# Columns of the modulation pieces: one batch, or one piece at a time between the projections

### What does this kernel compute?

```python
c_act = jax.nn.silu(c)
for l in range(DEPTH):
    mod = c_act @ w_ada[l] + b_ada[l]                       # 1024 x 6144
    sh1, sc1, g1, sh2, sc2, g2 = [m[:, None, :] for m in jnp.split(mod, 6, axis=-1)]
    u = x * (1.0 + sc1) + sh1
    y = hybrid_mixer(u, w_in[l], w_out[l], ...)             # mLSTM | conv | diff-attention | GLA
    x = layer_norm(ALPHA * x + (1.0 + g1) * y, ln1_g[l], ln1_b[l])
    u = x * (1.0 + sc2) + sh2
    y = moe(u, router_w, router_bias, w_gate[l], w_up[l], w_down[l])
    x = layer_norm(ALPHA * x + (1.0 + g2) * y, ln2_g[l], ln2_b[l])
```

### Which lines change?

The five `ada_columns` of pieces 4 to 8, made in a row between the second half's scores and the projection CB, are taken apart: piece 4 goes ahead of the projection GV1, piece 5 behind the first half's values, piece 6 ahead of CB, piece 7 behind it, and piece 8 joins 9 and 10 ahead of the output product, in bank 6. The signal that the second set of columns is ready comes behind piece 7. VectorE reads 16 columns from bank 2 and 16 from bank 6, where it was 20 and 12, and weighs piece 10 ahead of the first of these reads, where it was behind it.

```diff
                 y_turn(1, m_o, 2)
                 project(GV0)
                 diff_turn(0)
+
+                def columns_of(*ks):
+                    for k in ks:
+                        pe.wait_ge(A["ada_used"], weighed(k))
+                        last = ada_columns(k, *((2, 4 * (k - 4)) if k < 8 else (6, 4 * (k - 8))))
+                    return last
+
+                pe.wait_ge(A["yT_act"], 1)
+                columns_of(4)
                 project(GV1)
                 diff_values(0)
+                columns_of(5)
                 diff_scores(1)
-
-                pe.wait_ge(A["yT_act"], 1)
-                for k in range(4, 9):
-                    pe.wait_ge(A["ada_used"], weighed(k))
-                    last = ada_columns(k, 2, 4 * (k - 4))
-                last.then_inc(A["mod_mm"], 1)
+                columns_of(6)
                 project(CB)
+                columns_of(7).then_inc(A["mod_mm"], 1)
                 diff_turn(1)
                 diff_values(1)
@@
                 last.then_inc(A["grow_mm"], 1)
 
-                for k in (9, 10):
-                    pe.wait_ge(A["ada_used"], weighed(k))
-                    ada_columns(k, 6, 4 * (k - 9))
+                columns_of(8, 9, 10)
@@
                 out_product(0, range(DC - PR))
 
-                pe.wait_ge(A["ada_used"], weighed(11))
-                ada_columns(11, 6, 8).then_inc(A["mod_mm"], 1)
+                columns_of(11).then_inc(A["mod_mm"], 1)
                 y_turn(3, g_r, 4)
@@
                 dve.wait_ge(A["a_ready"], 4)
                 link(nc.vector.memset(g_att, 0.0))
 
+                weigh_ada(10)
                 dve.wait_ge(A["mod_mm"], 2)
-                more_mod(slice(2 * DC, 3 * DC + 12), PS[:, 2, 0:20])
-                weigh_ada(10)
+                more_mod(slice(2 * DC, 4 * DC), PS[:, 2, 0:16])
@@
                 dve.wait_ge(A["mod_mm"], 3)
-                more_mod(slice(3 * DC + 12, NMOD), PS[:, 6, 0:12])
+                more_mod(slice(4 * DC, NMOD), PS[:, 6, 0:16])
                 dve.wait_ge(A["mod_ready"], 3)
```

### What did one profiled run look like?

The page is one execution under the profiler, slowest core; times in us unless marked ns, Lnnn a source line. Parts: engine busy times, 40 slices in busy tenths (PEclk is TensorE's granted clock), DMA queues, the critical chain, the costliest instruction groups (busy, mean ns, idle before and its releaser), DMA issues.

```text
span 1045.7 us, 11477 instructions
## 1 busy us (share of the span) xinstructions
PE 978.7 (94%) x4564; PEld 744.0 (71%) x4564; DVE 799.4 (76%) x970; ACT 564.8 (54%) x575; POOL 3.7 (0%) x21
## 2 busy tenths in 40 slices
PE   5899999979999999999889999997999999999992
PEld 1647778457888878888646586854888888788871
DVE  1258888478888998988555587867798899899876
ACT  1314322366776777777333253225777777677752
POOL 1000000000000000000000000000000000000000
PEclk9999989999999999999999999999999999999996
DMA  9986862328999999999698596532599999999931
GB/s 338 387 313 246 311 237 87 121 84 280 392 356 340 356 365 337 385 396 362 248 349 319 205 334 242 184 121 80 164 381 369 336 349 375 338 363 393 386 125 41
DMA packets 131884, 297.88 MB, mean 285 GB/s; under 512 B 4465, under 2 KB 5105, under 8 KB 131825
## 3 DMA queue, kind: packets, MB, share of 16 engines
q1 hardware_dynamic: 130384, 292.74, 77.4%
q10 hardware_dynamic: 1440, 4.33, 1.2%
HBM read 296.01 MB, written 1.05 MB: 284 GB/s over the span
## 4 chain that ended last, share of the span: by engine, by line
PE 82%; DVE 11%; ACT 2%; DMA 2%; issue 2%; SPq 1%; ACTq 0%; DVEq 0%
PE PS L822 15%; PE PS L824 15%; PE PS L823 15%; PE PS L555 10%; PE PS L560 8%; PE PS L748 5%; DVE w_lo L1661 5%; PE PS L482 2%; PE PS L492 2%; PE PS L816 2%; DMA ring<-in 2%; PE PS L565 1%; PE PS L715 1%; ACT w_hi L1178 1%; DVE PS L1325 1%
## 5 line engine op out<-in xcount | busy, mean ns | idle before, releaser
L1661 DVE TENSOR_TENSOR w_lo<-raw,w_hi 128x2048 fp32r<-128x2048 f32 x192 | 436.8, 2289 | 59.2 <-ACT w_hi L1178 58.1
L1178 ACT ACTIVATE w_hi<-raw 128x2048 fp32r<-128x2048 f32 x188 | 359.2, 1915 | 67.8 <-PE PS L824 67.8
L822 PE MATMUL PS<-w_hi,gathered 128*128 128x512 f32 x512 | 202.2, 395 | 0.7 <-DVE w_lo L1661 0.7
L824 PE MATMUL PS<-w_hi,gathered 128*128 128x512 f32 x512 | 200.4, 391 | 0.0
L823 PE MATMUL PS<-w_lo,gathered 128*128 128x512 f32 x512 | 200.0, 391 | 0.0
L824 PEld LDWEIGHTS PS<-w_hi,gathered 128*128 128x128 f32 x512 | 96.4, 188 | 20.5
L822 PEld LDWEIGHTS PS<-w_hi,gathered 128*128 128x128 f32 x512 | 96.5, 188 | 20.0 <-issue 0.8
L823 PEld LDWEIGHTS PS<-w_lo,gathered 128*128 128x128 f32 x512 | 96.5, 189 | 19.3
L555 PE MATMUL PS<-uT,ring 128*128 128x256 f32 x448 | 106.4, 398 | 0.0
L822 PE MATMUL PS<-w_hi,hidT_hi 128*128 128x512 f32 x256 | 101.4, 396 | 3.6 <-DVE hidT_lo L1754 2.8
L823 PE MATMUL PS<-w_lo,hidT_hi 128*128 128x512 f32 x256 | 100.5, 393 | 0.0
(11 more groups left out here) (307 smaller groups left out, 991.8 us busy)
## 6 DMA issues: line engine op xcount, KB each, us to landing
raw<-in SPq DMA_DIRECT2D x192, 1024.0 KB, 7.8
ring<-in SPq DMA_DIRECT2D x42, 2048.0 KB, 11.2
ln_g<-in ACTq DMA_DIRECT2D x4, 512.0 KB, 5.0
ln_b<-in ACTq DMA_DIRECT2D x4, 512.0 KB, 6.6
x<-in SPq DMA_DIRECT2D x1, 1024.0 KB, 16.8
out<-x SPq DMA_DIRECT2D x2, 512.0 KB, 2.6
wa_t<-in SPq DMA_DIRECT2D x2, 256.0 KB, 13.6
cols_t<-in SPq DMA_DIRECT2D x2, 172.0 KB, 12.5
```

The source lines that it names most:

```text
L822: mm(bank, hi, high(slot)[:, cols], start=first, stop=False)
L824: return mm(bank, lo, high(slot)[:, cols], start=False, stop=final)
L1178: f(high(s), raw[:, n % 6, :], ACT.Copy).then_inc(B[f"hi_ready{s}"], 1)
L1661: tt(w_lo[:, s, :], raw[:, n % 6, :], high(s).bitcast(F32), ALU.subtract).then_inc(B[f"lo_ready{s}"], 1)
```

### How long did it take before?

| | |
|---|---|
| time, median of 3 runs | 1047.4 us (1046.15, 1047.4, 1057.22) |
| profiled execution, its own time | 1047.38 us |
| its span | 1045.7 us |
| mean granted TensorE clock | 0.975 |
| TensorE busy, matmul | 978.7 us (94%) |
| VectorE busy | 799.4 us (76%) |
| ScalarE busy | 564.8 us (54%) |
| chain that ended last | PE 82%, DVE 11%, ACT 2%, DMA 2% |

### What was predicted before the run?

TensorE was taken to bound the mixer, with CB's early finish lost waiting for VectorE and piece 8 adding 1.01 us: net about +0.45 us a layer, 1047.4 + 0.9 = 1048.3 us, range 1043.5 to 1055.0.

### What happened to the run time?

The kernel now needs 1.8% more time.

| | before | changed |
|---|---|---|
| time, median | 1050.8 us (4 runs, 1046.2 to 1057.2) | 1070.0 us (4 runs, 1065.3 to 1071.8) |
| ratio changed / before | | 1.018, 95% interval 1.014 to 1.023 |
| span of the profiled execution | 1045.7 us | 1066.6 us |
| mean granted TensorE clock | 0.975 | 0.953 |
| TensorE busy, matmul | 978.7 us | 991.7 us |

The kernel became 1.8% slower. It executes the same number of instructions, 11,477; VectorE does the same work in the same time, and TensorE's busy time grew by 13 us without one matmul more. (The trace holds two records for each of these float32 matmuls, so that x8 on a line are four matmuls, one piece.)

The account below looks back on a forecast made before the run.

Parts of the forecast that it names:

- TensorE bounds the stretch, the batch is thin, and the clock falls in it and makes CB 2.9 us longer: Layer 0 mixer: almost nothing streams during the five-piece batch; CB takes 9.89 us against CC's 6.96, a drop costing 2.93 us a layer.
- The gain on CB is lost in a wait for VectorE: Behind CB and piece 7: scores end 2.0 us later, TensorE stands 3.4 us, the turn comes only about 0.55 us earlier.
- Piece 8, now ahead of the output product where nothing hides it, costs 1.0 us a layer: Ahead of the output product: piece 8, formerly in the batch, adds 1.01 us.
- The wait leaves the clock up, in two cases of three by the prediction: Behind CB: GLA scores and CC keep their length; the clock falling in the new idle stretch got one chance in three.
- If the clock falls there, it costs 2.9 us a layer: New idle stretch behind CB: GLA scores pay 2.93 us in each layer, 1054.2 us in all; one chance in three.
- The strongest rival: Wait behind CB, rival stated with the filler experiment: clock falls however the wait is spent, 1069 us or more; no chance given.

### Why was the prediction wrong?

The prediction was 1048.3 us, within 1% of the kernel before; the changed kernel took 1070.0 us against 1050.8, 1.8% more. **The cause is the granted clock of TensorE.** Two of the spread pieces stand ahead of the attention scores that VectorE waits for, so VectorE is later and TensorE waits 3.6 us for it behind the projection CB; the clock falls from 1.00 to 0.50 in that wait and stays there for 20 us, over the GLA scores (48 records of small matmuls), which take 10.1 us instead of 5.8. With 3.7 us of throw-away matmuls in the wait and nothing else altered, the kernel took 1055.3 us, 0.2% over the kernel before instead of 1.8%: about 15 of the 19 us were gone.

Step by step:

- **TensorE bounds the stretch, the batch is thin, and the clock falls in it and makes CB 2.9 us longer: right.** With the pieces spread, CB took 7.15 us instead of 10.03, in the same view.
- **The gain on CB is lost in a wait for VectorE: right.** The scores came 1.8 us later, counted from the projection GV0 (forecast 2.0), VectorE passed the delay on through the maximum, piece 9 and the combination, and TensorE waited 3.62 us (forecast 3.4). The turn of the attention tiles began 0.6 to 0.8 us earlier, by the view (forecast 0.55). With the wait filled and piece 8 moved from ahead of the output product into it, neither fall was left and the kernel took 1051.1 us, ratio 1.000 (0.997 to 1.003) to the kernel before. CB's 2.9 us a layer can't be cashed in here: the turn began 30.9 us behind GV0's start with and without filler, when VectorE was done, against 31.5 us before the change.
- **Piece 8, now ahead of the output product where nothing hides it, costs 1.0 us a layer: right as far as it goes (0.9), but a second effect was missed.** Three pieces in a row ahead of the output product set off a fall of their own: its first part took 12.1 us instead of 10.4. With piece 8 alone moved behind piece 7, it was back at 10.4, and the kernel at 1064.7 us.
- **The wait leaves the clock up, in two cases of three by the prediction: this step failed.** The clock was 1.00 from 153 to 154 us, 0.56 in the next microsecond, both inside the wait, and then 0.50. The stretch with the 3.6 us wait, one thin piece ahead of it and a second wait of 0.9 us behind the turn is hardly fuller than the batch that had made the clock fall in the kernel before. The prediction saw this and still put its centre on the other side. The profile of before showed that the batch does it though TensorE is busy throughout, and nothing in it spoke for a 3.4 us wait, in which TensorE does nothing at all, being milder.
- **If the clock falls there, it costs 2.9 us a layer: this term was mis-sized, and, with the second fall, is what put 1070 out of the range.** The 2.9 us were the price of a fall that CB stood behind. Behind the new one stand the turn, the second values and the GLA scores, and there the clock didn't come back until 3 us into the next dense projection. The price was 0.9 + 5.6 + 1.6 = 8.1 us in layer 0 (turn and the wait behind it; values and scores; CC), near three times as much. With it, the second fall (1.7), piece 8 (0.9) and the earlier turn (0.8), (8.1 + 1.7 + 0.9 - 0.8) x 2 = 19.8 us, close to the measured 19.

The strongest rival, that the spread single-column matmuls bring the clock down however the wait is spent, fell: with them left where they are and only the wait filled, the clock stayed at 1.00 from 148 to 172 us. Nor is a true wait necessary. With the batch of five pieces moved behind CB in the kernel before, and nothing else changed, TensorE was busy by the records and the clock fell during their matmuls; the kernel took 1063.4 us, 1.1% more.

The Trainium skill, "TensorE: Matmul & The Clock Gate", section "What's actually happening", gives the clock two states, 1.2 and 2.4 GHz. The traces agree: of the 1066 windows of 1 us in the changed kernel's trace, 952 show 1.00 and 87 show 0.50; the other 27, with values between, lie each at an edge of a fall. The same page, section "HAM oscillation — how this bites in real kernels", says that a wait between bursts of matmuls takes the engine to half rate and that the next burst starts slow. The traces agree (1.00 at 153 us, 0.56 at 154 us, both in the wait, and the turn behind it took 1.54 us, where it took 0.88 us with the wait filled). They add that what stands behind the wait decides what the fall costs: 8.1 us here.

What stays open: how thin a stretch must be. With piece 7 ahead of CB and a wait of 1.8 us the clock stayed up (one execution, 1051.9 us, both layers); with piece 7 behind CB and the wait shortened to 1.2 us, by weighing piece 9 later on VectorE, it fell (1062.4 us). The stretches from the end of CB to the second values differ by 0.2 us in length. Some 1.9 us of the difference of spans lie outside the two mixer stretches and weren't followed. Falls at other places of the program (the router's small matmuls among them) differ from trace to trace, and the kernel before by itself took 1045.8 us in an execution with a mean granted clock of 0.975 and 1057.0 us in one with 0.959, so a lower clock goes with a longer time from one execution to the next, and a single execution can be several us off.

### What carries over to other kernels?

Price a fall of the clock by the work that will stand behind it, not by what stood behind the last one: with dense work behind a fall the loss was 1.7 us (output product) to 2.9 us (CB) here, while small matmuls ran at half rate for all their length, 10.1 us, and the dense projection behind them lost another 1.6 us. Before spreading a batch, follow what it delays on the other engines: two pieces ahead of a hand-over cost 1.8 us of latency on VectorE's chain, and turned a thin but busy stretch into an empty one. If a wait on TensorE can't be avoided, move dense matmuls of later work into it (those here had 256 columns each); even useless ones gained 15 us of 1070.

### What did the runs show that was not expected?

- Adding 3.7 us of matmuls a layer to the busiest engine made the kernel 1.4% faster than the changed one (1055.3 against 1070.0 us, medians of two sets of runs).
- The clock stayed at 0.50 through 10.1 us of back-to-back 64-column matmuls, TensorE busy throughout, and through their 5.8 us at 1.00 when it came in at 1.00. The same work keeps either level.
- Single-column matmuls let the clock fall as a wait does, with TensorE busy for 1.00 of 1.00 us in the window in which it fell to 0.75. Three pieces of them in a row ahead of the output product did it (2.57 us; four kernels, both layers), two didn't (1.68 us; four kernels, both layers); ahead of CB two did it (CB 8.84 us), one didn't (7.15 us).
